# Eight modulation vectors: two ahead of the projection, six in slots between its blocks, each slot's four products on four column groups

## The chip, the cores and the metric

The kernel runs on one core of a Trainium2 chip. The core has a matrix engine (TensorE, PE in the profile; its weight loads are listed as PEld), VectorE (DVE), ScalarE (ACT), GpSimd (POOL), SyncE (SP, which only issues transfers and waits) and 16 DMA engines that move data between main memory and the on-chip memories SBUF and PSUM. TensorE writes only to PSUM, which has eight banks of 128 partitions by 512 fp32 columns. The metric is the device time of one execution, in microseconds (us).

## The reference

An encoder layer for 1280 tokens (1024 of one request, 256 of another), width 1024, all in fp32. What matters here is its beginning:

```
mod  = silu(c) @ w_ada + b_ada            # c: 2 x 1024, w_ada: 1024 x 6144
sh1, sc1, g1, sh2, sc2, g2 = split(mod, 6)
h    = rmsnorm(x, ln1_g) * (1 + sc1) + sh1
proj = h @ w_in                           # 1024 x 2304
... rotary on qa, ka; norm and axial rotary on qb, kb
... attention, output projection with g1, MoE with sh2, sc2, ln2_g, g2
modf = silu(c) @ w_adaf + b_adaf          # 1024 x 2048, used at the very end with lnf_g
```

There are eight modulation vectors of 2 x 1024 (one row for each request). The projection needs only the first two, sh1 and sc1. The six others are used by later stages.

## The kernel before

Each stage is a block in which every engine has an instruction list of its own, with waits on semaphores written out by hand; a barrier stands between stages.

**stage_modulation.** SP loads w_ada and w_adaf as 64 chunks of 128 x 1024 (512 KB each) into a ring of six, and between them the 16 halves of rows of w_in (128 x 1152, 576 KB) into two buffers. TensorE transposes silu(c) into cT once and then multiplies each chunk: the stationary side is 128 x 2 (the two requests), the moving side the chunk, in two products of 512 columns (L252). After eight chunks VectorE adds the bias and, for three vectors, multiplies by a norm weight (L229, L234). GpSimd stores each row to `mods` in main memory (L193). ScalarE rounds each half of w_in to the upper part w_hi (L206), VectorE subtracts for the lower part w_lo (L217). Both parts stay in SBUF for the next stage.

**stage_projection.** Ten tiles of 128 tokens. For each tile: ScalarE squares x (L394), GpSimd raises the mean to the power -1/2 (L370), VectorE makes h (`make_h`, L437 and L440), TensorE transposes it (L514), ScalarE and VectorE split it into an upper and a lower part (L398, L399, L444), and TensorE multiplies it with w_in in five column blocks (L530), four of 512 columns and one of 256, numbered 0 to 4. A block is 24 products, three for each of eight k. The last tile takes the blocks in the order 3, 4, 0, 1, 2. Behind TensorE, ScalarE copies a finished block out of PSUM (L415, L413) and squares blocks 3 and 4 (L420). VectorE does the rotary for blocks 0 and 1 (`rope_a`), the split of the next tile's h in the place of block 2 (`split_lo`), and a norm with axial rotary for blocks 3 and 4 (`norm_b`, L471 to L490), in whose middle GpSimd raises to a power (L382). SP stores the blocks. VectorE's order in a tile is make_h for the next tile, then the blocks in TensorE's order. TensorE's order, which the change adds to, is this:

```python
for n in order(last):
    pe.wait_ge(bank_read[n], t + 1)
    for k in range(KC):
        for a, w in ((hT_hi, w_hi), (hT_hi, w_lo), (hT_lo, w_hi)):
            mm = pe.matmul(pp[n][:, 0:hi - lo], ...)
    mm.then_inc(proj_ready[n], 1)
    if n == 2 and not last:
        transposes(t + 1)
```

On all engines tiles 0 to 5 are a hardware loop of three passes with two tiles each; the rest is written out.

Of the kernel before, what the change touches and what calls it, by code (L numbers as in the profile page):

```python
# [116 lines left out]
def stage_modulation(nc, w_hi, w_lo, c_all, w_ada, b_ada, w_adaf, b_adaf, ln1_g, ln2_g, lnf_g, w_in, mods):  # L117

    NR, NW = 6, 2
    WHALF = IN_COLS // 2  # L120
    NC, NWC = 8 * KC, 2 * KC

    vectors = [(w_ada, b_ada, v * D, {1: ln1_g, 4: ln2_g}.get(v)) for v in range(6)] + [
        (w_adaf, b_adaf, 0, None), (w_adaf, b_adaf, D, lnf_g)]
    scales = [v for v in range(8) if vectors[v][3] is not None]
    with ExitStack() as ctx:
# [4 lines left out]
        cT = m.sb("cT", [P, KC, 2])  # L131
        ident = m.sb("ident", [2, 2])
        bias, norm_w, row = m.sb("bias", [2, 2, D]), m.sb("norm_w", [2, D]), m.sb("row", [2, 2, D])
# [3 lines left out]
                 "scaled", "norm_w_loaded")  # L137
        (c_loaded, silued, id_made, cT_ready, cT_copied, ring_used, hi_ready, lo_ready, row_ready,
         scaled, norm_w_loaded) = (m.sem(n) for n in names)
        ring_loaded, raw_loaded = m.sems("ring_loaded", NR), m.sems("raw_loaded", NW)  # L140
        bias_loaded, row_stored = m.sems("bias_loaded", 2), m.sems("row_stored", 2)
        block = ctx.enter_context(nc.Block())

        @block.sync
        def _(sp):
            sp.dma_start(c_sb[:], c_all).then_inc(c_loaded, 16)

            def load_w_in(n):
# [7 lines left out]
            for n in range(NC):  # L156
                v, k = divmod(n, KC)
                w, _, col, _ = vectors[v]
                if n >= NR:

                    sp.wait_ge(ring_used, n - NR + 1)
                sp.dma_start(ring[:, n % NR, :], w.rearrange("(p k) n -> p k n", k=KC)[:, k, col:col + D]
                             ).then_inc(ring_loaded[n % NR], 16)
                if n % (NC // NWC) == 0:
                    load_w_in(n // (NC // NWC))

        @block.gpsimd
        def _(pool):
            def load_bias(v):
                _, b, col, norm = vectors[v]  # L170
                if v >= 2:

                    pool.wait_ge(row_ready, v - 1)
                pool.dma_start(bias[:, v % 2, :], b[col:col + D].unsqueeze(0).to_broadcast([2, D])).then_inc(bias_loaded[v % 2], 16)
                if norm is not None:
                    if scales.index(v):

                        pool.wait_ge(scaled, scales.index(v))
                    pool.dma_start(norm_w[:], norm[:].unsqueeze(0).to_broadcast([2, D])).then_inc(norm_w_loaded, 16)

            load_bias(0)
            load_bias(1)
# [4 lines left out]
            for v in range(8):  # L187

                if v in scales:
                    pool.wait_ge(scaled, scales.index(v) + 1)  # L190
                else:
                    pool.wait_ge(row_ready, v + 1)
                pool.dma_start(mods[:, v, :], row[:, v % 2, :]).then_inc(row_stored[v % 2], 16)  # L193
                if v + 2 < 8:
                    load_bias(v + 2)
            for b in range(2):
                pool.wait_ge(row_stored[b], 16 * 4)

        @block.scalar
        def _(act):  # L200
            act.wait_ge(c_loaded, 16)
            act.activation(row[:, 0, :], c_sb[:], ACT.Silu).then_inc(silued, 1)
# [6 lines left out]
        def _(dve):  # L209
            dve.wait_ge(cT_ready, 1)  # L210
            dve.tensor_copy(cT[:].rearrange("p k s -> p (k s)"), pc[:, 0:2 * KC]).then_inc(cT_copied, 1)  # L211

            def split_lo(n):
# [3 lines left out]
                dve.tensor_tensor(w_lo[:, k, cols], wraw[:, n % NW, :], w_hi[:, k, cols].bitcast(F32),  # L217
                                  ALU.subtract).then_inc(lo_ready, 1)

            for v in range(8):  # L220
                for n in range(v * NWC // 8, (v + 1) * NWC // 8):
                    split_lo(n)

                dve.wait_ge(ring_used, (v + 1) * KC)
                dve.wait_ge(bias_loaded[v % 2], 16 * (v // 2 + 1))
                if v >= 2:

                    dve.wait_ge(row_stored[v % 2], 16 * (v // 2))
                dve.tensor_tensor(row[:, v % 2, :], pm[v % 2][:], bias[:, v % 2, :], ALU.add).then_inc(row_ready, 1)  # L229
                if v in scales:  # L230

                    dve.wait_ge(row_ready, v + 1)
                    dve.wait_ge(norm_w_loaded, 16 * (scales.index(v) + 1))
                    dve.scalar_tensor_tensor(out=row[:, v % 2, :], in0=row[:, v % 2, :], scalar=1.0, in1=norm_w[:], op0=ALU.add,  # L234
                                             op1=ALU.mult).then_inc(scaled, 1)

        @block.tensor
        def _(pe):
            pe.wait_ge(silued, 1)
            pe.wait_ge(id_made, 2)  # L240
            for k in range(KC):
                mm = pe.transpose(pc[:, 2 * k:2 * k + 2], row[:, 0, k:D:KC], ident[:])
            mm.then_inc(cT_ready, 1)
            pe.wait_ge(cT_copied, 1)
            for n in range(NC):
                v, k = divmod(n, KC)
                pe.wait_ge(ring_loaded[n % NR], 16 * (n // NR + 1))
                if v >= 2 and k == 0:

                    pe.wait_ge(row_ready, v - 1)  # L250
                for j in range(D // HALF):
                    mm = pe.matmul(pm[v % 2][:, j * HALF:(j + 1) * HALF], cT[:, k, :], ring[:, n % NR, j * HALF:(j + 1) * HALF],  # L252
# [3 lines left out]


def stage_projection(nc, w_hi, w_lo, x_all, mods, rope_tab, qn_g, kn_g, q_dram, k_dram, v_dram):
    with ExitStack() as ctx:
        m = Memory(nc, ctx, "prj")  # L260
        x = m.sb("x", [P, 2, D])
        rope = m.sb("rope", [P, 2, 160])
        h = m.sb("h", [P, D])
        hT_hi, hT_lo = m.sb("hT_hi", [P, 2, KC, P], F32R), m.sb("hT_lo", [P, 2, KC, P], F32R)
        stage = m.sb("stage", [P, IN_COLS])
        values = m.sb("values", [P, NHA, VW])
        a1, sh1 = m.sb("a1", [P, D]), m.sb("sh1", [P, D])
        sq, t1 = m.sb("sq", [P, 512]), m.sb("t1", [P, 512])
        t1b = m.sb("t1b", [P, 128])
        gqk = m.sb("gqk", [P, 2, HD])  # L270
# [6 lines left out]
        names = ("const_made", "mods_loaded", "ss_ready", "ms_ready", "rstd_ready", "h_mul", "h_ready", "tp_ready",  # L277
                 "hi_ready", "hT_ready", "reduced", "ms8_ready", "rs8_ready", "dve_own")
        (const_made, mods_loaded, ss_ready, ms_ready, rstd_ready, h_mul, h_ready, tp_ready, hi_ready, hT_ready, reduced,
         ms8_ready, rs8_ready, dve_own) = (m.sem(n) for n in names)  # L280
        x_loaded, rope_loaded = m.sems("x_loaded", 2), m.sems("rope_loaded", 2)
# [5 lines left out]
        LOOPS, LAST = 3, NT - 1  # L287

        def tiles(eng, body, steps=None, per=None):

            with eng.Fori(0, LOOPS) as i:
                if steps:
                    steps.enter(i, per)
                for b in range(2):
                    body(2 * i + b, b, i, 0, False)
                if steps:
                    steps.leave(LOOPS)
            for t in range(2 * LOOPS, NT):
                body(t, t % 2, t // 2, int(t + 1 >= NT0), t == LAST)
# [5 lines left out]
        stores = [(q_dram, 0, 0, 512), (k_dram, 0, 512, 1024), (v_dram, 0, 0, VA), (q_dram, 512, 1536, 2048)]  # L305

        @block.sync
        def _(sp):
# [6 lines left out]
            def load_mods(s):  # L315
                sp.dma_start(sh1[:], mods[s, 0, :].unsqueeze(0).to_broadcast([P, D])).then_inc(mods_loaded, 16)
                sp.dma_start(a1[:], mods[s, 1, :].unsqueeze(0).to_broadcast([P, D])).then_inc(mods_loaded, 16)

            load_x(0, 0)
            load_mods(0)  # L320
            sp.dma_start(gqk[:, 0, :], qn_g[:].unsqueeze(0).to_broadcast([P, HD])).then_inc(mods_loaded, 16)
            sp.dma_start(gqk[:, 1, :], kn_g[:].unsqueeze(0).to_broadcast([P, HD])).then_inc(mods_loaded, 16)
            load_rope(0, 0)
            load_x(1, 1)
            load_rope(1, 1)

            def body(t, b, u, s_next, last):
# [5 lines left out]
                if peeled and t == NT0 - 2:  # L333

                    sp.wait_ge(h_ready, NT0)
                    load_mods(1)
                for n in order(last):
                    if n == 4:
                        sp.wait_ge(staged[4], t + 2)
                        sp.dma_start(k_dram[bass.ts(t, P), WA:WA + 128], stage[:, 2048:2176]).then_inc(stored[4], 16)  # L340
                        sp.dma_start(v_dram[bass.ts(t, P), VA:VA + 128], stage[:, 2176:2304]).then_inc(stored[4], 16)
                        continue
                    dst, c, lo, hi = stores[n]
# [5 lines left out]
                    rows = values[:].rearrange("p h d -> p (h d)") if n == 2 else stage[:, lo:hi]  # L349
                    sp.dma_start(dst[bass.ts(t, P), c:c + hi - lo], rows).then_inc(stored[n], 16)  # L350
# [2077 lines left out]
```

## Time and profile before

| | us |
|---|---|
| median of 3 runs | 1788.64 (1784.96 to 1791.53) |
| the profiled execution | 1788.42 |
| its span, first to last instruction | 1786.5 |
| TensorE busy in the span | 1574.8 |
| mean granted clock of TensorE | 0.934 of full speed |

Busy time is counted for each engine by itself. Records of TensorE overlap: one lasts from its first column to its last result, while the next has already begun, so the distance from start to start is the price of one in a row. The clock is given as a share of 2.4 GHz; it is 1.00 or 0.50 at a time, and a stretch that holds both shows a value between. A line such as `x256 | 111.5, 598 | 0.3 <-DVE` says: 256 instructions, 111.5 us busy in all, 598 ns each on the mean, 0.3 us idle before them, ended by VectorE.

### The profile page before, as it was taken

Reading aid. Unit: us, or ns where it says so; the run is one execution under the profiler, and the core shown is the slowest. Engines: PE = TensorE matmul, PEld = TensorE weight load, DVE = VectorE, ACT = ScalarE, POOL = GpSimd, SP = SyncE. Lnnn points to the kernel's source line nnn. Section 1 sums busy time; section 2 is a strip of 40 time slices with the busy share of each in tenths; the row PEclk is TensorE's granted clock in tenths of the full one; section 3 lists DMA queues with packets and bytes.
Section 4 is the critical chain, followed back from the end, with each engine's and each line's share of the span. In section 5 each row is a group of like instructions: output and inputs, shape, how many; then the busy total and the mean of one; then the engine's idle time right before and its main releaser. Section 6 shows DMA issues by size and latency. Waiting matters only on the chain. (4 is left out here: it accounts for less than half of the span.)

```text
span 1786.5 us, 24637 instructions
## 1 busy us (share of the span) xinstructions
PE 1574.8 (88%) x7910; PEld 1248.9 (70%) x7910; DVE 1140.3 (64%) x1793; ACT 892.8 (50%) x1334; POOL 290.4 (16%) x348
## 2 busy tenths in 40 slices
PE   9969999987899899987489952999999999999954
PEld 1117888877899777776368842788888888888731
DVE  2223344434566588885444446789898998989738
ACT  2111222215566566665222211787878787878721
POOL 0000111112111233332200001101111010100034
PEclk9988999997999899998689975999999999999977
DMA  9961122219711211110342354699999999999755
GB/s 384 395 240 46 65 80 87 69 55 336 190 37 29 61 37 42 49 54 30 132 152 109 112 191 182 211 399 410 405 404 406 404 400 406 407 405 403 272 207 228
DMA packets 154637, 381.02 MB, mean 213 GB/s; under 512 B 34460, under 2 KB 61340, under 8 KB 154564
## 3 DMA queue, kind: packets, MB, share of 16 engines
q1 hardware_dynamic: 141860, 335.88, 51.0%
q0 software_dynamic: 8096, 27.42, 4.1%
q10 hardware_dynamic: 4608, 16.78, 2.3%
q8 instruction: 41, 0.67, 0.2%
q14 instruction: 32, 0.26, 0.0%
HBM read 320.80 MB, written 59.24 MB: 213 GB/s over the span
## 5 line engine op out<-in xcount | busy, mean ns | idle before, releaser
L1960 DVE TENSOR_TENSOR exp_w_lo<-ring_raw,exp_w_hi 128x1024 fp32r<-128x1024 f32 x376 | 438.2, 1221 | 46.6 <-ACT exp_w_hi L1904 42.3
L1904 ACT CAST exp_w_hi<-ring_raw 128x1024 fp32r<-128x1024 f32 x376 | 368.1, 1051 | 52.5 <-PEq L93 30.4
L530 PE MATMUL prj_pp<-in_w_hi,prj_hT_hi 128*128 128x512 f32 (+1 forms) x400 | 149.5, 374 | 2.4 <-DVE prj_hT_lo L444 2.4
L530 PE MATMUL prj_pp<-in_w_lo,prj_hT_hi 128*128 128x512 f32 (+1 forms) x400 | 148.3, 371 | 0.0
L530 PE MATMUL prj_pp<-in_w_hi,prj_hT_lo 128*128 128x512 f32 (+1 forms) x400 | 148.2, 371 | 0.0
L1131 DVE CUSTOM_DVE_ANT_0 gqa_s<-gqa_sc,gqa_zero 128x1024 f32<-128x1024 f32 (+1 forms) x80 | 84.0, 1061 | 56.4 <-PE gqa_sc L1251 39.8
L1093 ACT CAST gqa_p_hi<-gqa_tp 128x512 fp32r<-128x512 f32 x136 | 73.6, 589 | 80.1 <-PE gqa_tp L1267 80.0
L252 PE MATMUL mod_pm<-mod_ring,mod_cT 128*2 128x512 f32 x256 | 111.5, 598 | 0.3 <-DVE mod_cT L211 0.3
L790 DVE CUSTOM_DVE_ANT_0 dil_s<-dil_sc,dil_counts 128x256 f32<-128x256 f32 x144 | 55.4, 422 | 83.2 <-PE dil_sc L870 75.3
L1874 POOL COPY exp_rows<-route_tokens 128x1 int32 (+1 forms) x32 | 35.7, 1116 | 438.9 <-PE exp_txp L2011 438.9
L2027 PE MATMUL exp_pa<-exp_w_hi,exp_xT_hi 128*128 128x512 f32 x256 | 104.8, 409 | 2.4 <-DVE exp_xT_lo L1964 2.4
L2027 PE MATMUL exp_pb<-exp_w_hi,exp_xT_hi 128*128 128x512 f32 x256 | 102.1, 399 | 3.8 <-DVE exp_w_lo L1960 3.8
L2027 PE MATMUL exp_pa<-exp_w_hi,exp_xT_lo 128*128 128x512 f32 x256 | 102.1, 399 | 0.0
L2027 PE MATMUL exp_pb<-exp_w_hi,exp_xT_lo 128*128 128x512 f32 x256 | 101.9, 398 | 0.0
L2027 PE MATMUL exp_pa<-exp_w_lo,exp_xT_hi 128*128 128x512 f32 x256 | 101.8, 398 | 0.0
L2027 PE MATMUL exp_pb<-exp_w_lo,exp_xT_hi 128*128 128x512 f32 x256 | 101.7, 397 | 0.0
L1141 DVE TENSOR_TENSOR gqa_p_lo<-gqa_tp,gqa_p_hi 128x512 fp32r<-128x512 f32 x136 | 87.3, 683 | 1.3 <-ACT gqa_p_hi L1093 1.2
L530 PEld LDWEIGHTS prj_pp<-in_w_hi,prj_hT_hi 128*128 128x128 f32 x400 | 76.2, 190 | 15.3 <-DVE prj_hT_lo L444 2.8
L2038 PE MATMUL exp_py<-exp_w_hi,exp_hT_hi 128*128 128x512 f32 x256 | 84.5, 411 | 2.1 <-DVE exp_hT_lo L1969 2.1
L530 PEld LDWEIGHTS prj_pp<-in_w_hi,prj_hT_lo 128*128 128x128 f32 x400 | 76.0, 190 | 13.0
L530 PEld LDWEIGHTS prj_pp<-in_w_lo,prj_hT_hi 128*128 128x128 f32 x400 | 76.2, 190 | 12.4
L252 PEld LDWEIGHTS mod_pm<-mod_ring,mod_cT 128*2 128x2 f32 x256 | 21.7, 85 | 89.3 <-issue 85.0
(317 smaller groups left out, 3505.7 us busy)
## 6 DMA issues: line engine op xcount, KB each, us to landing
ring_raw<-in_w SPq DMA_DIRECT2D x376, 512.0 KB, 6.0
mod_ring<-in_w_ada SPq DMA_DIRECT2D x48, 512.0 KB, 6.8
y<-exp_y ACTq DMA_DIRECT2D x32, 512.0 KB, 7.1
y<-dil_zeros SPq DMA_DIRECT2D x1, 9728.0 KB, 31.4
mod_wraw<-in_w_in SPq DMA_DIRECT2D x16, 576.0 KB, 7.2
mod_ring<-in_w_adaf SPq DMA_DIRECT2D x16, 512.0 KB, 6.0
prj_x<-in_x_all SPq DMA_DIRECT2D x10, 512.0 KB, 3.6
q<-prj_stage SPq DMA_DIRECT2D x20, 256.0 KB, 2.0
```

What stands on the lines that cost most here:

```text
L252: mm = pe.matmul(pm[v % 2][:, j * HALF:(j + 1) * HALF], cT[:, k, :], ring[:, n % NR, j * HALF:(j + 1) * HALF], start=(k == 0), stop=(k == ...
L530: mm = pe.matmul(pp[n][:, 0:hi - lo], a[:, b, k, :], w[:, k, lo:hi], start=(k == 0 and w is w_hi and a is hT_hi), stop=(k == KC - 1 and a ...
L790: step = dve.tensor_tensor_reduce(s[:, n % 2, x, :], sc[n % 2][:, x * WIN:(x + 1) * WIN], counts[:, table, :], -SCALE, 3e38, ALU.add, ALU. ...
L1093: act.copy(*halves(p_hi, u, hh, half)).then_inc(hi_kept[half], 1)
L1131: step = dve.tensor_tensor_reduce(s[:, n % 2, c], sc[n % 2][:, c], zero[:].to_broadcast([P, w]), -SCALE, 3e38, ALU.add, ALU.min, neg_max[: ...
L1141: dve.tensor_tensor(lo, src, hi.bitcast(F32), ALU.subtract).then_inc(lo_kept[half], 1)
L1874: pool.tensor_copy(rows[:, b:b + 1], tokens[:, bass.ds(e, 1)]).then_inc(rows_ready, 1)
L1904: act.copy(w_hi[:, to, :], src).then_inc(hi_done, 1)
L1960: dve.tensor_tensor(w_lo[:, to, :], raw_at(e, c)[0], w_hi[:, to, :].bitcast(F32), ALU.subtract).then_inc(lo_done, 1)
L2027: mm = pe.matmul(out[:], a[:, b, k, :], w[:, to, r * FE:(r + 1) * FE], start=(k == 0 and w is w_hi and a is xT_hi), stop=(k == KC - 1 and ...
L2038: mm = pe.matmul(py[:, half * HALF:(half + 1) * HALF], a[:, k, :], w[:, to, half * HALF:(half + 1) * HALF], start=(k == 0 and w is w_hi an ...
```

## The change

Stage one makes only the vectors 0 and 1, with a ring of three chunks and three buffers for w_in; it loads all 16 chunks first, then the w_in halves, and among these the first two tiles of x, the tables, and the first `mods` rows for the next stage (class First holds their buffers). The bias is loaded straight into `row`.

The six other vectors are made in the projection stage. Each is cut into four parts of 256 columns, each part into two halves of four k: 48 slots. A slot stands on TensorE behind each projection block (50 blocks, so the last two have none), numbered 5t + the block's place in the tile. Its four products each have 32 stationary columns of cT, of which two are the requests and the others belong to neighbours or padding, and write to partitions 32k to 32k+32 of one PSUM bank. An even slot starts a part, the odd one behind it adds to it. VectorE then copies the 128 x 256 sums to SBUF (`groups`), TensorE multiplies them with a 128 x 2 matrix of ones and zeros (`gather`) that adds the four groups, and VectorE adds the bias (`take_row`). The part's next owner, the even slot two further on, waits for that copy (`grouped`). SP loads the slots' weights (512 KB in 1 KB rows, ring of two), the biases, and stores the rows, all between its stores of blocks. The hardware loop is written out, `stage` loses the 512 columns that it didn't use, and `t1b` becomes a part of `t1`.

```diff
-    NR, NW = 6, 2
+    NR, NW = 3, 3
-    NC, NWC = 8 * KC, 2 * KC
+    NV, NC, NWC = 2, 2 * KC, 2 * KC
...
+            for n in range(NWC):
                 k, half = divmod(n, 2)
                 if n >= NW:
                     sp.wait_ge(lo_ready, n - NW + 1)
                 sp.dma_start(wraw[:, n % NW, :], ...).then_inc(raw_loaded[n % NW], 16)
+                if n == NW:
+                    first.load_tiles(sp, x_all, rope_tab, qn_g, kn_g)
+                if n == NWC - 3:
+                    sp.wait_ge(row_stored, 32)
+                    first.load_mods(sp, mods, 0)
...
+            for v in range(NV):
+                dve.wait_ge(ring_used, (v + 1) * KC)
+                dve.wait_ge(bias_loaded[v], 16)
+                dve.tensor_tensor(row[:, v, :], row[:, v, :], pm[v][:], ALU.add).then_inc(row_ready, 1)
+            dve.wait_ge(row_ready, 2)
+            dve.wait_ge(norm_w_loaded, 16)
+            dve.scalar_tensor_tensor(out=row[:, 1, :], ...).then_inc(scaled, 1)
+            for n in range(NWC):
...
# stage_projection, SP, ahead of the store of block n
                 for n in order(last):
+                    slot = 5 * t + order(last).index(n) + NR
+                    if slot < NSLOT:
+                        load_ring(slot)
+                    slot -= NR + LAG
+                    if slot >= 2 and slot % 2 == 0 and slot <= NSLOT:
+                        store_row(slot // 2 - 1)
+                    if slot >= 2 and slot % 2 == 1 and slot // 2 + 1 < len(PARTS):
+                        load_bias(slot // 2 + 1)
...
# VectorE, ahead of its work on block n
                 for n in order(last):
+                    slot = 5 * t + order(last).index(n)
+                    if slot and slot % 2 == 0 and slot <= NSLOT:
+                        i = slot // 2 - 1
+                        if i:
+                            take_row(i - 1)
+                        dve.wait_ge(ring_used, (i + 1) * KC // KS)
+                        if i:
+                            dve.wait_ge(mod_summed, i)
+                        dve.tensor_copy(groups[:], pm[:, 0:CW]).then_inc(grouped, 1)
...
# TensorE, behind projection block n
+            def modulate(i):
+                if i >= NSLOT:
+                    if i == NSLOT:
+                        sum_groups(len(PARTS) - 1)
+                    return
+                part, c = divmod(i, KC // KS)
+                pe.wait_ge(ring_loaded[i % NR], 16 * (i // NR + 1))
+                if part and c == 0:
+                    pe.wait_ge(grouped, part)
+                for k in range(KS):
+                    mm = pe.matmul(pm[32 * k:32 * k + 32, 0:CW], cT[:, 2 * (c * KS + k):2 * (c * KS + k) + 32], ring[:, i % NR, k, :], start=(c == 0), stop=(c == 1))
+                mm.then_inc(ring_used, 1)
+                if c and part:
+                    sum_groups(part - 1)
+
+            def sum_groups(part):
+                if part == 0:
+                    pe.wait_ge(gather_made, 3)
+                else:
+                    pe.wait_ge(row_ready, part)
+                pe.wait_ge(grouped, part + 1)
+                pe.matmul(pm[0:2, CW:2 * CW], gather[:], groups[:], start=True, stop=True).then_inc(mod_summed, 1)
...
                     if n == 2 and not last:
                         transposes(t + 1)
+                    modulate(5 * t + order(last).index(n))
```

In the projection stage CW is 256, KS is 4, NR and LAG are 2; KC is 8.

## Rows read from the trace of the kernel before

**Rows 1.** Busy time by stretch: length, engines with record counts, clock, DMA share, GB/s.
```profile
0.00:138.60 138.60, 114.50 (x273) 24.20 (x273) 38.32 (x31) 24.03 (x24) 12.46 (x33) 0.93 0.86 332
138.60:396.50 257.90, 257.90 (x1272) 218.83 (x1272) 108.04 (x247) 51.76 (x103) 33.98 (x57) 0.99 0.19 66
```

**Rows 2.** Instructions grouped by line and shape, 0 to 190 us.
```profile
L252 PE MATMUL mod_pm<-mod_ring,mod_cT 128*2 128x512 f32 x256 | 111.5, 598 | 0.3 <-DVE mod_cT L211 0.3
...
L217 DVE TENSOR_TENSOR in_w_lo<-mod_wraw,in_w_hi 128x1152 fp32r<-128x1152 f32 x16 | 21.6, 1348 | 36.7 <-ACT in_w_hi L206 36.7
L206 ACT CAST in_w_hi<-mod_wraw 128x1152 fp32r<-128x1152 f32 x16 | 18.4, 1151 | 87.3 <-DMA mod_wraw<-in_w_in 87.3
...
L229 DVE TENSOR_TENSOR mod_row<-mod_pm,mod_bias 2x1024 f32<-2x1024 f32 x8 | 9.7, 1212 | 42.9 <-PE mod_pm L252 42.9
```

**Rows 3.** DMA issues, 0 to 125 us: count, size, median us to landing.
```profile
mod_ring<-in_w_ada SPq DMA_DIRECT2D x48, 512.0 KB, 6.8
mod_wraw<-in_w_in SPq DMA_DIRECT2D x16, 576.0 KB, 7.2
```

**Rows 4.** DMA issues, 130 to 400 us.
```profile
q<-prj_stage SPq DMA_DIRECT2D x20, 256.0 KB, 2.0
prj_x<-in_x_all SPq DMA_DIRECT2D x8, 512.0 KB, 3.6
```

**Rows 5.** Timeline: start, length, engine, line. First and last products of the modulation.
```profile
5.07 25.30 PE L252 MATMUL mod_pm<-mod_ring,mod_cT 128*2 128x512 f32 x55 [0.27 <-DVE mod_cT L211]
5.88 0.13 PEld L252 LDWEIGHTS mod_pm<-mod_ring,mod_cT 128*2 128x2 f32 x1 [0.72 <-issue]
...
109.61 7.03 PE L252 MATMUL mod_pm<-mod_ring,mod_cT 128*2 128x512 f32 x16
```

**Rows 6.** Timeline of the seam between the two stages.
```profile
117.92 1.21 DVE L234 SCALAR_TENSOR_TENSOR mod_row<-mod_row,mod_norm_w 2x1024 f32<-2x1024 f32 x1
...
123.80 0.33 SPq L310 DMA_DIRECT2D prj_x<-in_x_all  x1
...
127.64 1.06 ACT L394 ACTIVATE prj_h<-prj_x 128x1024 f32<-128x1024 f32 x1 [18.54 <-DMA prj_x<-in_x_all]
...
129.15 0.57 POOL L370 TENSOR_TENSOR prj_rstd<-prj_ms,prj_neghalf 128x1 f32<-128x1 f32 x1
131.53 1.28 DVE L437 SCALAR_TENSOR_TENSOR prj_h<-prj_x,prj_rstd,prj_a 128x1024 f32<-128x1024 f32 x1 [12.40 <-DMA prj_gqk<-in_kn_g]
...
138.59 0.79 PE L530 MATMUL prj_pp<-in_w_hi,prj_hT_hi 128*128 128x512 f32 x1 [2.42 <-DVE prj_hT_lo L444]
```

**Rows 7.** Timeline of TensorE at a tile's end: blocks 3, 4, 0.
```profile
240.63 0.39 PE L530 MATMUL prj_pp<-in_w_hi,prj_hT_lo 128*128 128x512 f32 x1
...
240.85 0.28 PE L530 MATMUL prj_pp<-in_w_hi,prj_hT_hi 128*128 128x256 f32 x1
...
243.72 0.40 PE L530 MATMUL prj_pp<-in_w_hi,prj_hT_hi 128*128 128x512 f32 x1
```

**Rows 8.** Timeline of ScalarE and VectorE at the same tile's end.
```profile
241.05 0.59 ACT L415 COPY prj_stage<-prj_pp 128x512 f32<-128x512 f32 x1 [4.40 <-PE prj_pp L530]
...
247.74 0.69 DVE L490 TENSOR_TENSOR prj_stage<-prj_t,prj_sq 128x512 f32<-128x512 f32 x1
...
251.40 0.29 DVE L490 TENSOR_TENSOR prj_stage<-prj_t,prj_sq 128x128 f32<-128x128 f32 x1
...
253.27 1.23 DVE L440 TENSOR_TENSOR prj_h<-prj_h,prj_sh 128x1024 f32<-128x1024 f32 x1
```

**Rows 9.** TensorE by stretch in later stages: length, busy, clock, DMA share, GB/s.
```profile
1123.00:1126.80 3.80, 0.01 (x1) 1.00 0.46 138
...
1127.40:1130.80 3.40, 3.40 (x10) 0.50 0.84 242
...
719.80:721.30 1.50, 0.07 (x1) 1.00 0.00 0
721.30:725.00 3.70, 3.69 (x25) 1.00 0.18 71
```

More of the change, by code:

```diff
@@ L113, in make_identity, with stage_modulation @@
                       pattern=[[-1, P]], channel_multiplier=1).then_inc(sem, 1)
[L117 to L119 removed]
+def stage_modulation(nc, w_hi, w_lo, cT, first, x_all, c_all, w_ada, b_ada, ln1_g, w_in, rope_tab, qn_g, kn_g, mods):
+    NR, NW = 3, 3
     WHALF = IN_COLS // 2
[L121 to L125 removed]
+    NV, NC, NWC = 2, 2 * KC, 2 * KC
     with ExitStack() as ctx:
@@ L154, in load_w_in @@
                              ).then_inc(raw_loaded[n % NW], 16)
[L156 to L165, printed above, removed]
+                if n == NW:
[3 more added lines that the diff above has]
+                    first.load_mods(sp, mods, 0)
         @block.gpsimd
         def _(pool):
[L169 to L182, printed above, removed]
+            for v in range(NV):
+                pool.dma_start(row[:, v, :], b_ada[v * D:(v + 1) * D].unsqueeze(0).to_broadcast([2, D])).then_inc(bias_loaded[v], 16)
+            pool.dma_start(norm_w[:], ln1_g[:].unsqueeze(0).to_broadcast([2, D])).then_inc(norm_w_loaded, 16)
             pool.memset(ident[:], 0.0).then_inc(id_made, 1)
@@ L186, in _ @@
                                pattern=[[-1, 2]], channel_multiplier=1).then_inc(id_made, 1)
[L187 to L197, printed above, removed]
+            pool.wait_ge(row_ready, 1)
+            pool.dma_start(mods[:, 0, :], row[:, 0, :]).then_inc(row_stored, 16)
+            pool.wait_ge(scaled, 1)
+            pool.dma_start(mods[:, 1, :], row[:, 1, :]).then_inc(row_stored, 16)
+            pool.wait_ge(row_stored, 32)
         @block.scalar
@@ L216, in split_lo @@
                 dve.wait_ge(hi_ready, n + 1)
[L217 to L235, printed above, removed]
+                dve.tensor_tensor(w_lo[:, k, cols], wraw[:, n % NW, :], w_hi[:, k, cols].bitcast(F32), ALU.subtract).then_inc(lo_ready, 1)
         @block.tensor
@@ L286, in stage_projection, with tiles @@
         bank_read = copied[:3] + squared[3:]
[L287 to L298, printed above, removed]
+        LAST = NT - 1
+        PLACE = (slice(0, 512), slice(512, 1024), None, slice(1024, 1536), slice(1536, 1792))
+        vectors = [(w_ada, b_ada, v * D, {4: ln2_g}.get(v)) for v in range(2, 6)] + [(w_adaf, b_adaf, 0, None), (w_adaf, b_adaf, D, lnf_g)]
+        PARTS = [(v, part) for v in range(len(vectors)) for part in range(D // CW)]
+        SCALED = [i for i, (v, _) in enumerate(PARTS) if vectors[v][3] is not None]
+        NSLOT = len(PARTS) * KC // KS
+        ring = m.sb("ring", [P, NR, KS, CW])
+        row, norm_w = m.sb("row", [2, 2, CW]), m.sb("norm_w", [2, CW])
+        groups, gather = m.sb("groups", [P, CW]), m.sb("gather", [P, 2])
+        pm = m.ps("pm", (P, HALF))
+        ring_loaded, bias_loaded = m.sems("ring_loaded", NR), m.sems("bias_loaded", 2)
+        ring_used, row_ready, scaled, norm_w_loaded, row_stored = (
+            m.sem(n) for n in ("ring_used", "row_ready", "scaled", "norm_w_loaded", "row_stored"))
+        gather_made, grouped, mod_summed = m.sem("gather_made"), m.sem("grouped"), m.sem("mod_summed")
+        def tiles(eng, body):
+            for t in range(NT):
                 body(t, t % 2, t // 2, int(t + 1 >= NT0), t == LAST)
@@ L348, in body @@
                         sp.wait_ge(staged[n], t + 1)
-                    rows = values[:].rearrange("p h d -> p (h d)") if n == 2 else stage[:, lo:hi]
-                    sp.dma_start(dst[bass.ts(t, P), c:c + hi - lo], rows).then_inc(stored[n], 16)
+                    rows = values[:].rearrange("p h d -> p (h d)") if n == 2 else stage[:, PLACE[n]]
+                    sp.dma_start(dst[bass.ts(t, P), c:c + w], rows).then_inc(stored[n], 16)
                 if not peeled or t + 2 < NT:
@@ L467, in norm_b @@
                 W = H * HD
-                v = stage[:, BLOCKS[n][0]:BLOCKS[n][0] + W]
+                v = stage[:, PLACE[n].start:PLACE[n].start + W]
                 v3 = v.rearrange("p (h d) -> p h d", d=HD)
@@ L502, in body @@
                         split_lo(t + 1, 1 - b)
-            tiles(dve, body, own, 2 * 8)
+            tiles(dve, body)
+            take_row(len(PARTS) - 1)
         @block.tensor
```

140 lines of the change are left out of this document (97 added, 43 removed).

## The prediction

> **What bounds the kernel now.** I read the page first, then busy time by stretch, the instructions grouped by line, the DMA issues, and last the timeline at the seam and at one tile boundary. The first two stages fill 396.5 us of the 1786.5 us span [rows 1]. In the first TensorE and the DMA engines are both nearly full; in the second TensorE is busy for all of its 257.9 us while VectorE works 108.0 us and the DMA share is 0.19. The change moves TensorE work out of a stage that two resources bound together into one that TensorE alone bounds. So two things have to be priced: how much sooner stage one ends, and what each slot adds to TensorE's unbroken row. The rest of the kernel isn't touched; I leave it as it is.
>
> **Stage one, as it is.** An fp32 product with 512 columns is two records (256 for 128 products) [rows 2]; 16 records in a row take 7.03 us, 0.43 each [rows 5]. A chunk of 1024 columns is four records, 1.72 us, and 64 chunks are 110 us. That is nearly the whole stretch from the first product at 5.07 to the last near 116. The next stage's first projection product starts at 138.59 [rows 6].
>
> **Stage one, after.** (a) 16 chunks in a ring of three. A buffer's round is its landing (3.6 us for 512 KB when little else is moving [rows 4]; 6.8 when the DMA is full [rows 3]; I take 3.8), its products 1.72 and some 0.15 of signals: 5.7 us for three chunks, 1.89 each. The first three chunks start at 5.07 and lose about 1.4 us to the half clock (records 0.81 apart at 5.07 instead of 0.43 [rows 5]), so they end near 11.6; 13 more take 24.6: **36.2**. (b) The split of the projection's weight now waits for the rows: two of 1.21 us behind the last chunk [rows 2, 6], 38.7. The first lower half frees a buffer at 40.1. From there a buffer's round is landing (4.2: 576 KB beside the new x and table loads), the ACT cast 1.15, the VectorE subtraction 1.35 [rows 2], 0.25 of signals: 6.95 us for three of the remaining 13 halves. The fourth ends at 47.0, the sixteenth four rounds later, **75**. (c) Between the last VectorE work (119.13) and the next stage's first DMA lie 4.7 us [rows 6], most of them the landing of a row's store. Now both rows are stored long before; I take 1.5, so 76.5. (d) From the first Square (127.64) to the first product 10.95 us pass, of which 1.8 (129.72 to 131.53) are a wait for the mods and gains loads [rows 6]. These are now issued inside stage one: 9.15, so **85.7**. Saved: 138.6 − 85.7 = **53 us**. Bounds: with no landing to wait for, 16 subtractions run back to back from 38.7 and 67 are saved; with landings of 7.2 as under full load [rows 3], rounds of 10 us, 38.
>
> **The slots on TensorE.** Six vectors by four parts by two halves are 48 slots of four products with 256 columns, and 24 summing products. A 256-column fp32 product is 0.43 by the 512-column records. No row shows products on column groups. Below: all four overlap, 0.43 a slot. Above: one after the other, 1.72, plus a drain into and out of the narrow form, 0.16 each (a 512-column record lasts 0.39 and the next starts 0.23 after it [rows 7]): 2.1. I take 1.1: each product is two records, the second on the same group as its first, so in order only a product's second and its successor's first can overlap; five halves of 0.215 remain out of eight. 48 × 1.1 = **53 us**. The summing products are 0.5 each with their signals, **12 us**.
>
> The Trainium skill (TensorE: Matmul & The Clock Gate, Part 3) has column-packed products start about 4 ns apart and measured 2.38 times for three. By it a slot would be near the lower bound, 0.43. The Trainium skill (TensorEngine Tiling (Array Packing), Key Properties) says that a change of the tiling mode drains TensorE, which speaks for the upper part of my bounds. No run here shows either.
>
> **The new wait.** This is the step that I think decides. Every even slot starts a new part in the same PSUM columns, and so waits for `grouped`: VectorE's copy of the part before. That copy stands in VectorE's queue behind all of its work on the block before. Mostly this is ready, since a block of 512 columns gives VectorE 5.45 us. At two places in every two tiles it isn't. Call P the moment at which TensorE goes from block 3 to block 4 (240.85 [rows 7]).
> - Even tile, block 4. VectorE ends block 3's norm at 248.43 [rows 8], P + 7.6, since the chain runs ScalarE copy and square, reduce, GpSimd's power, then four passes. Then take_row and the copy, 0.35 and 0.4 (1.21 for 1024 columns [rows 2]) and signals, 0.9 in all: P + 8.5. TensorE is there after a slot, a sum and block 4 (2.87 us [rows 7]): P + 1.6 + 2.87. It stands for 4.0 us. This happens at slots 4, 14, 24, 34, 44, and in the last tile, whose order begins with blocks 3 and 4, at slot 46: 6 times, **24 us**.
> - Even tile, block 0 (slots 10, 20, 30, 40). VectorE has first to end block 4's norm (251.69) and the next tile's h (254.50 [rows 8]), P + 13.65, and with the same 0.9, P + 14.55. TensorE has two slots, a sum, block 4 and block 0, 2.7 + 2.87 + 5.45: P + 11.0. It stands for 3.5 us, 4 times, **14 us**.
>
> Behind the waiting slot stand the next projection block and everything that follows on TensorE; nothing else can fill the gap.
>
> **The clock.** After 3.8 us with next to no work the granted clock of the stretch that began with the new products was 0.50 for 3.4 us; after an idle 1.5 us it stayed at 1.00 [rows 9]. Stalls of 3.5 to 4.0 us lie near the first. A stretch of 3.4 us at 1.2 in place of 2.4 GHz loses 1.7 us; I take 8 of 10: **14 us** (bounds 0 and 20).
>
> **What I cost at nothing.** The ring's loads: a slot's 512 KB is asked for when the slot two before is done, at least 8.3 us ahead, against 3.6 us of landing at a DMA share of 0.19 [rows 1, 4]; if SP came 5 us late, the slots would wait in turn. VectorE's 24 copies and additions, about 18 us, lie beside TensorE, except where counted. The unrolled loops and moved columns of `stage` change no duration that I can see. At the end the last row's store comes after the wait for the others: **2 us** [rows 4].
>
> **Sum.** 53 + 12 + 24 + 14 + 14 + 2 = 119 added, 53 saved: +66. The profiled execution took 1788.42 us, its span 1786.5 and 1.9 around it, and it lies 0.2 below the median of 1788.64. So **1854 us**, slower by 3.7%. The stalls soften the unknown slot price, because a dearer slot arrives later at the same VectorE signal: at 0.43 I get 21 + 12 + 48 + 17 + 2 = 100 (+47, 1835), at 2.1 with little clock loss 101 + 12 + 24 + 4 + 2 = 143 (+90, 1878). Stage one moves each by 14 either way.
>
> **Rivals.**
> 1. Full overlap of the four groups, the stalls as above: 1835. For it: distinct groups have nothing in common but the moving side. Against it: the two records of each product. The rule of the Trainium skill named above would give this case. Chance 0.22.
> 2. No overlap, 1.72 a slot: 83 + 12 + 29 + 8 + 2 = 134, so +81, 1869. The one-by-one records of stage one speak for it. 0.14.
> 3. The wait for `grouped` is hidden, with my slot price: 53 + 12 + 2 − 53 = +14, 1802. It needs VectorE's chain behind block 3 to end within about 4.5 us of P; the rows say 7.6. 0.09.
> 4. The other side: overlap at 0.43 and no stalls, 21 + 12 + 2 − 53 = −18, 1770. The mechanism is that TensorE's additions fall under 53 us; with the stalls counted even free slots don't reach this. 0.10.
> My forecast, a middling slot price with the stalls, has 0.40; what is left, 0.05, is no change through errors in stage one.
>
> **Range and chances.** From rival 3 less a little for stage one, to rival 2 and the dear end of the slot: 1812 to 1882, which leaves out rival 4 and most of rival 3. About 0.5%, 9 us, is what a measurement here can tell from no change. Slower by more: the forecast and rivals 1 and 2 with most of rival 3, 0.83. Faster: 0.11. Within: 0.06.
>
> **What the next profile would show.** Right: stage one's VectorE work ends near 75 and the first projection product starts near 86; TensorE's waits name the `groups` copy some ten times with 3 to 5 us each, at the ends of the tiles named, with a half-clock stretch behind most; the products of the slots start closer together than 0.43 us but not together; the projection stretch takes some 375 us instead of 258. Wrong: no TensorE wait for that copy, ring loads as the releaser, or products spaced by a few ns. The prediction fails most simply if stage one saves well over 67 us or the copy is ready in time.

## The result, and the profile after

The changed kernel takes 1862.11 us (median of 4 runs, 1857.77 to 1864.61) against 1789.07 us before (median of 4 runs): ratio 1.0408, 95% interval 1.0378 to 1.0438. It is slower by 4.1%, or 73 us. 1854 us, a range of 1812 to 1882 and a chance of 0.83 for slower had been forecast. The balance below shows that several terms of the sum were wrong and partly cancelled, so that the number came closer than its terms. All windows, waits and rows below are of one profiled execution of each kernel.

Busy time by stretch, in the order stage one, projection, rest:

```profile
0.00:100.30 100.30, 36.31 (x80) 7.22 (x80) 29.11 (x25) 24.03 (x24) 5.23 (x19) 0.71 0.65 217
100.30:471.00 370.70, 328.97 (x1704) 243.06 (x1704) 126.91 (x306) 52.32 (x103) 33.64 (x58) 0.91 0.35 112
471.00:1862.10 1391.10, 1198.54 (x6367) 1002.79 (x6366) 993.96 (x1515) 816.88 (x1207) 243.12 (x258) 0.93 0.62 229
```

Against [rows 1], stage one ends 38.3 us sooner (100.3 for 138.6), the projection is 112.8 us longer (370.7 for 257.9), and the rest is 1391.1 for 1390.0. In the projection TensorE is no longer busy throughout: 328.97 of 370.70. TensorE's list of waits says what for (total us, times, longest):

```profile
PE prj_pm L582 <- DVE prj_groups L551: 41.7, 10, 4.7
```

This is the new wait, ten times and 41.7 us: 26.6 us in six waits behind block 4 and 15.1 us in four behind block 0. One of the six, at the end of an even tile, and in front of it the first of the four, in the timeline (start, length, engine, and in brackets the idle time before and its releaser):

```profile
179.24 1.08 PE L582 MATMUL prj_pm<-prj_ring,in_cT 128*32 128x256 f32 x8 [3.65 <-DVE prj_groups L551]
...
201.98 0.64 PE L582 MATMUL prj_pm<-prj_ring,in_cT 128*32 128x256 f32 x8
...
205.78 0.28 PE L609 MATMUL prj_pp<-in_w_hi,prj_hT_lo 128*128 128x256 f32 x1
210.26 1.08 PE L582 MATMUL prj_pm<-prj_ring,in_cT 128*32 128x256 f32 x8 [4.21 <-DVE prj_groups L551]
...
211.87 0.63 PE L609 MATMUL prj_pp<-in_w_lo,prj_hT_hi 128*128 128x512 f32 x1
212.29 0.63 PE L609 MATMUL prj_pp<-in_w_hi,prj_hT_lo 128*128 128x512 f32 x1
```

VectorE in the same place:

```profile
203.21 0.69 DVE L500 TENSOR_REDUCE prj_ss<-prj_sq 128x8 f32<-128x512 f32 x1 [5.06 <-ACT prj_sq L449]
205.93 0.69 DVE L504 TENSOR_TENSOR prj_stage<-prj_stage,prj_rs 128x512 f32<-128x512 f32 x1 [2.03 <-POOL prj_rs L411]
...
208.77 0.69 DVE L519 TENSOR_TENSOR prj_stage<-prj_t,prj_sq 128x512 f32<-128x512 f32 x1
209.38 0.40 DVE L525 TENSOR_TENSOR prj_row<-prj_row,prj_pm 2x256 f32<-2x256 f32 x1
209.71 0.41 DVE L551 COPY prj_groups<-prj_pm 128x256 f32<-128x256 f32 x1
```

TensorE leaves block 3 at 201.98 and is done with block 4 at about 206.05. The copy stands behind the last pass of block 3's norm (208.77) and the row's addition, and the slot starts at 210.26. VectorE itself stood idle for 2.03 us in the middle of that norm, while GpSimd raised to a power. Behind the wait the records of 512 columns lie 0.43 us apart (211.87 to 212.29) until about 215.3, elsewhere 0.23. The stretches say that this is the granted clock, 0.50 (1.2 of 2.4 GHz) behind the idle 4.21 us:

```profile
210.20:215.40 5.20, 5.14 (x18) 3.49 (x19) 3.97 (x9) 0.61 (x2) 1.60 (x4) 0.50 0.64 195
215.40:218.00 2.60, 2.60 (x13) 2.12 (x12) 0.00 (x0) 0.00 (x0) 0.00 (x0) 0.96 0.68 198
```

It is so behind all ten waits: over the 10 us from the end of each, the clock is between 0.70 and 0.85 (TensorE alone; the lowest and the highest):

```profile
253.98:263.98 10.00, 10.00 (x43) 0.70 0.53 154
328.69:338.69 10.00, 10.00 (x48) 0.85 0.76 234
```

What these ten stretches lack to 1.00 adds up to 23.8 us.

At full clock and without a wait, a slot with a summing product behind it and one without look like this:

```profile
218.66 0.40 PE L609 MATMUL prj_pp<-in_w_hi,prj_hT_lo 128*128 128x512 f32 x1
218.98 0.64 PE L582 MATMUL prj_pm<-prj_ring,in_cT 128*32 128x256 f32 x8
219.44 0.59 PE L594 MATMUL prj_pm<-prj_groups,prj_gather 128*2 128x256 f32 x2
219.96 0.50 PE L609 MATMUL prj_pp<-in_w_hi,prj_hT_hi 128*128 128x512 f32 x1
...
225.35 0.39 PE L609 MATMUL prj_pp<-in_w_hi,prj_hT_lo 128*128 128x512 f32 x1
225.67 0.64 PE L582 MATMUL prj_pm<-prj_ring,in_cT 128*32 128x256 f32 x8
226.24 0.50 PE L609 MATMUL prj_pp<-in_w_hi,prj_hT_hi 128*128 128x512 f32 x1
226.58 0.40 PE L609 MATMUL prj_pp<-in_w_lo,prj_hT_hi 128*128 128x512 f32 x1
```

From a slot's start to the summing product behind it 0.46 us pass (218.98 to 219.44), for four products of two records each. All that a lone slot adds is more: 0.89 instead of 0.23 from the record before it to the one behind (225.35 to 226.24), and 0.34 instead of 0.23 to the next (226.58). That is 0.66 + 0.11 = 0.77 us. A summing product adds 0.41 (1.30 from 218.66 to 219.96, against 0.89).

Stage one, in the timeline and in the DMA issues up to 125 us:

```profile
44.13 1.21 DVE L199 TENSOR_TENSOR mod_row<-mod_row,mod_pm 2x1024 f32<-2x1024 f32 x1 [19.46 <-PE mod_pm L222]
...
87.54 2.78 DVE L208 TENSOR_TENSOR in_w_lo<-mod_wraw,in_w_hi 128x1152 fp32r<-128x1152 f32 x2 [2.88 <-ACT in_w_hi L187]
93.28 1.28 DVE L466 SCALAR_TENSOR_TENSOR prj_h<-in_x,prj_rstd,in_a 128x1024 f32<-128x1024 f32 x1 [2.97 <-POOL prj_rstd L399]
...
100.34 0.80 PE L609 MATMUL prj_pp<-in_w_hi,prj_hT_hi 128*128 128x512 f32 x1 [2.42 <-DVE prj_hT_lo L473]
```

```profile
mod_wraw<-in_w_in SPq DMA_DIRECT2D x16, 576.0 KB, 7.1
mod_ring<-in_w_ada SPq DMA_DIRECT2D x16, 512.0 KB, 4.4
```

The chunks are done at 44.1 (36.2 had been forecast), the last subtraction ends at 90.3 (75), and the first projection product comes at 100.34 (85.7). The landings grew: a median of 4.4 for the 3.8 that I took, and of 7.1 for 4.2.

**The balance,** in us, from the two traces:

| term | predicted | measured | from |
|---|---|---|---|
| stage one ends sooner | −53 | −38.3 | stretches |
| 48 slots | +53 | +37 | 48 × 0.77 |
| 24 summing products | +12 | +10 | 24 × 0.41 |
| waits for the copy | +38 | +41.7 | waits |
| half clock behind them | +14 | +24 | the ten stretches; experiments 1 and 2 |
| the rest of the kernel | +2 | +1.1 | stretches |
| sum | +66 | +75.5 (spans: +75.6) | |

### The profile page after: what moved, and what is told of

Its sections match the earlier page's. It is cut to its first block and busy times, and to the rows that moved or that the text cites. A ratio compares the mean times of both kernels' runs of the same rounds, so it can differ in the third digit from the quotient of the medians.

```text
span 1862.1 us, 25071 instructions
## 1 busy us (share of the span) xinstructions
PE 1563.8 (84%) x8150; PEld 1253.1 (67%) x8150; DVE 1150.0 (62%) x1845; ACT 893.2 (48%) x1334; POOL 282.0 (15%) x334
## 5 line engine op out<-in xcount | busy, mean ns | idle before, releaser
L609 PE MATMUL prj_pp<-in_w_hi,prj_hT_hi 128*128 128x512 f32 (+1 forms) x400 | 162.3, 406 | 2.4 <-DVE prj_hT_lo L473 2.4
L609 PE MATMUL prj_pp<-in_w_lo,prj_hT_hi 128*128 128x512 f32 (+1 forms) x400 | 155.8, 390 | 0.0
L609 PE MATMUL prj_pp<-in_w_hi,prj_hT_lo 128*128 128x512 f32 (+1 forms) x400 | 155.1, 388 | 0.0
L444 ACT COPY prj_stage<-prj_pp 128x512 f32<-128x512 f32 (+1 forms) x40 | 21.3, 533 | 225.5 <-PE prj_pp L609 225.5
L609 PEld LDWEIGHTS prj_pp<-in_w_hi,prj_hT_hi 128*128 128x128 f32 x400 | 80.5, 201 | 40.7 <-issue 24.3
L609 PEld LDWEIGHTS prj_pp<-in_w_hi,prj_hT_lo 128*128 128x128 f32 x400 | 80.1, 200 | 15.0
L609 PEld LDWEIGHTS prj_pp<-in_w_lo,prj_hT_hi 128*128 128x128 f32 x400 | 80.7, 202 | 13.4
L2118 PE MATMUL exp_py<-exp_w_lo,exp_hT_hi 128*128 128x512 f32 x256 | 80.9, 397 | 0.0
```

The lines of the kernel that those rows point to most:

```text
L444: act.copy(stage[:, PLACE[n]], pp[n][:, 0:hi - lo]).then_inc(copied[n], 1)
L609: mm = pe.matmul(pp[n][:, 0:hi - lo], a[:, b, k, :], w[:, k, lo:hi], start=(k == 0 and w is w_hi and a is hT_hi), stop=(k == KC - 1 and a ...
L2118: mm = pe.matmul(py[:, half * HALF:(half + 1) * HALF], a[:, k, :], w[:, to, half * HALF:(half + 1) * HALF], start=(k == 0 and w is w_hi an ...
```

## The experiments

The theory after the result: the change is slow because the copy of the groups stands behind the norm in VectorE's queue; the waits themselves and the clock that falls behind them cost some 65 us together, the slots less. The rivals: the slots' thin products lower the clock by themselves; the slots are dear and the waits hide it; stage one is limited by bytes, so its share can't be had back.

The kernel before was timed again beside the experiments: 1791.96 us (median of 13) beside 1 to 4, 1789.75 (median of 11) beside 5 to 7. Medians of different series can thus differ by some 3 us for no reason of the kernels; the traces are compared beside them.

**1. The copy taken early.** VectorE takes the groups inside the norm of block 3 or 4, right after the reduce, where it would wait for GpSimd's power; elsewhere in its old place.

```diff
+            def take_groups(slot):          # the same lines as before, once for each slot
+                if slot and slot % 2 == 0 and slot <= NSLOT and slot not in taken:
...
# norm_b, behind the reduce
+                take_groups(5 * t + order(last).index(n) + 1)
...
                 for n in order(last):
                     slot = 5 * t + order(last).index(n)
-                    if slot and slot % 2 == 0 and slot <= NSLOT:
-                        ...
+                    take_groups(slot)
```

> VectorE takes the finished groups earlier: behind a norm block it does so while it waits for GpSimd's power, in place of after the norm. Same instructions, same waits. If the ten waits of TensorE for the groups copy (41.7 us) and the half clock behind them (about 26 us) are what the slots cost beyond their products: no wait of TensorE over 1 us for that copy, the clock 1.00 all through the projection, and about 1794 us (1786 to 1802), level with the kernel before. If something else stands behind that wait (the ring's loads, or VectorE itself late): the waits change their name and the time stays above 1830.

Measured: 1796.07 us (median of 10), ratio to the kernel before 1.0028, interval 1.0006 to 1.0051. That is 66 us less than the changed kernel, and 0.3% above the kernel before, within the 0.5% called no change, though the interval lies above 1. No wait for the groups is left in the list of waits. In VectorE's timeline the copy fits where it had stood idle:

```profile
185.34 0.69 DVE L500 TENSOR_REDUCE prj_ss<-prj_sq 128x8 f32<-128x512 f32 x1 [5.08 <-ACT prj_sq L449]
185.94 0.40 DVE L526 TENSOR_TENSOR prj_row<-prj_row,prj_pm 2x256 f32<-2x256 f32 x1
186.27 0.41 DVE L544 COPY prj_groups<-prj_pm 128x256 f32<-128x256 f32 x1
188.06 0.69 DVE L505 TENSOR_TENSOR prj_stage<-prj_stage,prj_rs 128x512 f32<-128x512 f32 x1 [1.39 <-POOL prj_rs L411]
```

The wait for GpSimd is 1.39 us there instead of 2.03. The projection products (first and last start stand behind the durations), and the stretch:

```profile
L616 PE MATMUL prj_pp<-in_w_hi,prj_hT_hi x400: 278/388/793, 95.9 to 400.5; 128*128 128x512 f32 x107, 128*128 128x256 f32 x27
...
L616 PE MATMUL prj_pp<-in_w_hi,prj_hT_lo x400: 276/394/628, 97.0 to 400.9; 128*128 128x512 f32 x107, 128*128 128x256 f32 x27
```

```profile
100.30:401.00 300.70, 300.70 (x1693) 224.59 (x1691) 124.25 (x301) 52.44 (x103) 34.19 (x56) 1.00 0.43 138
```

The clock is 1.00 although the slots are all there, so thin products alone didn't lower it here. From first to last product it is 305.0 us, 47 more than before [rows 1], which is what the 48 slots and 24 sums cost (37 + 10). The changed kernel takes 370.5 for the same (100.3 to 470.8). Of the difference, 65.5, the waits are 41.7; the other 23.8 are what the stretches behind the waits lack in clock.

**2. The gaps filled.** Where the wait had been, TensorE runs 18 products into a buffer that nobody reads. This adds work and takes none away.

```diff
+                    if i % 10 in (0, 4) or i == 46:
+                        t = i // 5
+                        pe.wait_ge(hT_ready, min(t + 1 + int(i % 10 == 4), NT))
+                        for _ in range(18):
+                            pe.matmul(tp[:, 0:HALF], hT_hi[:, t % 2, 0, :], w_hi[:, 0, 0:HALF], start=True, stop=True)
```

> In the ten places where TensorE waits for the groups copy it first does 18 products more into PSUM columns that nobody reads (about 4.1 us at full clock), so the wait is as long as before but TensorE isn't idle. If the idle gaps are what halves the clock: 1.00 all through the projection, and about 1837 us, 25 less than the changed kernel. If the thin slot products are what halves it: the half-clock stretches stay, and the time is 1860 or more.

Measured: 1839.02 us (median of 4), ratio 1.0267, interval 1.0243 to 1.0291; 23 us faster than the changed kernel, by work that nobody needs. Wait, filling and stretch:

```profile
PE prj_pm L586 <- DVE prj_groups L551: 1.3, 3, 0.4
```

```profile
196.50 4.28 PE L583 MATMUL prj_tp<-in_w_hi,prj_hT_hi 128*128 128x512 f32 x18
```

```profile
100.30:450.00 349.70, 342.87 (x1874) 257.65 (x1872) 124.06 (x301) 52.87 (x104) 33.05 (x56) 1.00 0.37 119
```

The ten fillings take 42.8 us, about as long as the waits had been, and the clock stays at 1.00. From first to last product it is 348.8 us (95.3 to 444.1), 21.7 less than in the changed kernel, although fillings and remaining waits are 2.4 us longer than its waits: 24.1 us for the clock, as in experiment 1. So it was the gaps that halved the clock, and the loss behind them is over half of the gaps themselves.

**3. The next stage's loads later.** In stage one the loads of x, the tables and the mods go behind the last half of w_in.

```diff
-                if n == NW:
+                if n == NWC - 1:
                     first.load_tiles(sp, x_all, rope_tab, qn_g, kn_g)
-                if n == NWC - 3:
                     sp.wait_ge(row_stored, 32)
                     first.load_mods(sp, mods, 0)
```

> In stage one the loads of x, the tables and the mods go behind the last w_in half in place of among them. If these loads are what stretches the w_in rounds: the last subtraction ends near 83 in place of 90.3, and the first Square waits some 4 us for x; in all 1857 to 1862. If three buffers with their landings set the pace by themselves: the subtractions end near 88 to 90 all the same and the late x adds 4: 1864 to 1867.

Measured: 1861.89 us (one run), no different from the changed kernel. Its end of stage one:

```profile
81.57 1.36 DVE L207 TENSOR_TENSOR in_w_lo<-mod_wraw,in_w_hi 128x1152 fp32r<-128x1152 f32 x1 [2.63 <-ACT in_w_hi L186]
87.02 1.28 DVE L465 SCALAR_TENSOR_TENSOR prj_h<-in_x,prj_rstd,in_a 128x1024 f32<-128x1024 f32 x1 [4.09 <-DMA in_a<-mods]
```

The subtractions end at 82.9 and not at 90.3, which by the expectation would mean that the loads in between stretch the rounds. But the runs of experiments 1, 2, 4 and 5 have the changed kernel's stage one too, and there the subtractions end at 85.3 to 86.7 and the first product comes at 95.9, 95.3, 96.8 and 95.7: the profiled run of the changed kernel is a late one. Against those, this order ends the subtractions 2 to 4 us sooner, gives back some 1 us in a wait for the mods (4.09 us, where the changed kernel waits 2.97 for GpSimd), and has the first product 1 to 3 us sooner (94.1). So the loads in between explain a few of the 10 to 12 us by which those runs miss the forecast of 75; from one run this is weak evidence.

**4. One column group.** The four products of a slot accumulate on one group, in the same order of work; VectorE's copy and the summing product read 32 partitions.

```diff
-                    mm = pe.matmul(pm[32 * k:32 * k + 32, 0:CW], ..., start=(c == 0), stop=(c == 1))
+                    mm = pe.matmul(pm[0:32, 0:CW], ..., start=(c == 0 and k == 0), stop=(c == 1 and k == KS - 1))
...
-                pe.matmul(pm[0:2, CW:2 * CW], gather[:], groups[:], start=True, stop=True)
+                pe.matmul(pm[0:2, CW:2 * CW], gather[0:32, :], groups[0:32, :], start=True, stop=True)
```

> The four products of a slot add up on one column group; the summing product then has 32 partitions. If the four groups overlap and one group can't: a slot takes 1.75 us in place of 0.55, 58 us in all, of which the stalls take up some 17 to 25: about 1895 to 1905 us. If the products of a slot cost the same wherever they are put: 1862.

Measured: 1896.44 us (one run), 34 us over the changed kernel. A slot and the waits:

```profile
154.60 0.40 PE L609 MATMUL prj_pp<-in_w_hi,prj_hT_lo 128*128 128x512 f32 x1
154.93 1.91 PE L582 MATMUL prj_pm<-prj_ring,in_cT 128*32 128x256 f32 x8
156.77 0.51 PE L609 MATMUL prj_pp<-in_w_hi,prj_hT_hi 128*128 128x512 f32 x1
157.12 0.40 PE L609 MATMUL prj_pp<-in_w_lo,prj_hT_hi 128*128 128x512 f32 x1
...
163.38 1.91 PE L582 MATMUL prj_pm<-prj_ring,in_cT 128*32 128x256 f32 x8
165.22 0.59 PE L594 MATMUL prj_pm<-prj_groups,prj_gather 32*2 32x256 f32 x2
```

```profile
PE prj_pm L582 <- DVE prj_groups L551: 22.7, 10, 3.3
```

The products take 1.84 us (163.38 to 165.22) where four groups take 0.46. In all a slot adds 1.94 + 0.12 = 2.06 us (154.60 to 156.77, and on to 157.12) against 0.77: 48 × 1.29 = 62 us more. Only 34 arrive, since the later slot finds the copy nearer: the waits fall from 41.7 to 22.7, and with them the clock's loss. Six of the ten waits are still 2.8 to 3.3 us long, and over the 10 us behind them the clock is 0.71 to 0.87; the four others are 1.0 to 1.4 us long, and behind them it stays at 1.00. One of each kind (behind waits of 2.83 and 1.42 us):

```profile
217.73:227.73 10.00, 10.00 (x37) 0.84 0.49 154
265.87:275.87 10.00, 10.00 (x43) 1.00 0.47 154
```

The six lack 10.9 us in sum, where the ten of the changed kernel lack 23.8.

**5. Both, early copy and one group.** Edits 1 and 4 together, so that the slots' price stands without waits.

> The early taking of the groups, and the four products of a slot on one column group (they accumulate there, and the summing product reads that one group). It separates the worth of the four column groups from the stalls. Own theory: 48 slots of 1.84 us instead of 0.46 us add 66 us to the 1796 us of the early variant: 1862 us (1855 to 1868), with no wait for groups. Rival: a part of the longer slot is hidden or the stalls come back; then under 1850 or above 1875 us.

Measured: 1858.91 us (one run). No wait for the groups; the stretch is unbroken:

```profile
100.00:460.00 360.00, 360.00 (x1672) 249.77 (x1671) 125.16 (x295) 52.13 (x103) 33.29 (x56) 1.00 0.37 114
```

It is 63 us over the early copy alone, as 48 × 1.29 = 62 says. The 66 expected counted the products and not what a slot costs beyond them, the way into and out of the narrow form: 0.31 us on four groups and 0.22 on one.

**6. Deeper rings in stage one.** Six chunk buffers in place of three (three of them borrowed from the next stage's x and work tile), five buffers for w_in, its first five halves between the chunks; x and the tables behind half 9, the mods behind half 12.

```diff
-    NR, NW = 3, 3
+    NR, NW = 6, 3
...
+        ring = [own_ring[:, i, :] for i in range(3)] + [first.x[:, 0, :], first.x[:, 1, :], first.a1[:]]
+        bufs = [wraw[:, i, :] for i in range(3)] + [flat[:, i * WHALF:(i + 1) * WHALF] for i in range(2)]
...
+                if n in (6, 8, 10, 12, 14):
+                    load_w_in((n - 6) // 2)
+            for n in range(5, NWC):
+                load_w_in(n)
```

> Stage one alone is changed: six chunk buffers instead of three (the next stage's x tile pair and its first work tile lend three), the w_in halves are loaded through five buffers, the first five of them between the chunks, and x, the tables and the modulation loads go behind half 9 and half 12. Own theory: stage one is paced by buffers that come free only after their consumers, not by bytes, so with deeper rings the projection's first product moves from 100 us to about 65 us and the time to about 1827 us (1820 to 1838), the ten waits of the projection unchanged at about 42 us. Rival: the transfers set the pace themselves; then the first product comes at 85 us or later and the time stays at 1847 us or above.

Measured: 1837.8 us (median of 4), ratio 1.0261, interval 1.0228 to 1.0295. The first product comes at 72.87, and the last subtraction ends at 62.74:

```profile
61.38 1.36 DVE L212 TENSOR_TENSOR in_w_lo<-mod_ring,in_w_hi 128x1152 fp32r<-128x1152 f32 x1
```

```profile
0.00:62.00 62.00, 31.46 (x72) 6.50 (x72) 24.54 (x21) 20.77 (x18) 3.28 (x11) 0.81 0.86 326
```

The changed kernel's stage one, for comparison (chunks, then w_in; DMA share and GB/s stand last):

```profile
0.00:44.00 44.00, 34.28 (x72) 5.65 (x72) 1.48 (x3) 3.71 (x4) 2.77 (x10) 0.97 0.70 231
44.00:91.00 47.00, 0.09 (x1) 0.00 (x0) 23.88 (x18) 17.05 (x15) 0.52 (x1) 0.50 0.62 213
```

With the shallow rings the DMA engines were 0.70 and 0.62 busy at 231 and 213 GB/s: waiting for buffers, not bytes, set most of the pace. With the deeper ones they are 0.86 busy at 326, which is the share of stage one before [rows 1]. That transfers now set much of it, and that this is why the first product comes at 73 and not at the 65 of the expectation and 24 us are won and not 35, is argued and not tested. Nor does this run tell apart the depth of the rings and the earlier start of w_in among the chunks. The ten waits are there as before (41.7 us).

**7. Early copy and deeper rings.** Edits 1 and 6 together.

> The two edits together: VectorE takes the groups inside the norm block (no wait for groups left) and the deeper rings of stage one. Own theory: the two gains add, 66 us of the first (1862 to 1796) and about 35 us of the second, so about 1760 us (1750 to 1772), some 1.7% under the kernel before. Rival: the earlier projection meets a ring or a wait that the later one did not, and the time stays within 0.5% of the kernel before (1780 to 1800 us).

Measured: 1777.78 us (median of 6) against 1789.75 for the kernel before: ratio 0.9919, interval 0.9894 to 0.9943. It is faster than the kernel before by 0.8%, little but clear of the interval, and than the changed kernel by 4.5%. The stretch of the projection behind its first 6.6 us:

```profile
79.00:379.00 300.00, 300.00 (x1689) 224.03 (x1687) 124.25 (x301) 52.39 (x103) 34.12 (x56) 1.00 0.45 138
```

No ring and no copy is waited for there. It misses its expectation by 18 us: 11 of them are the deeper rings' smaller gain. The rest of this trace, from 379.0 to 1776.4, is 1397.4 us where the changed kernel has 1391.1. From the last projection product on, the other eight traces take 1390 to 1395 us for this part, which no edit touches; so some of the 6 us is scatter between executions, and the cause stays open.

## Why the prediction was right

**The new wait was the step that decides, as said.** Ten waits were named with their slots and 3 to 5 us each; ten of 4.2 us on the mean came, at exactly those slots and for the reason given. Of the mechanism at block 4, the slot was to start 8.5 us behind block 3; it did so 8.3 us behind (201.98 to 210.26). Experiment 1 shows that the place of the copy in VectorE's queue is the whole cause of the waits: moved by a few instructions, it makes TensorE wait nowhere.

**The price of a slot failed, in its middle value.** "Five halves of 0.215 remain out of eight" is wrong; 1.1 us was taken and 0.77 measured. The eight records of a slot take 0.46 us, the lower bound (0.43) with 0.03 on it. That is the price of two records (experiment 4: eight on one group in 1.84 us, 0.23 each), so the four groups ran side by side with both records of each product. The way into and out of the narrow form, 0.31 in all, is real, and only the upper bound had it. The mechanism was that of rival 1, full overlap with the waits as above; its 1835 lies 27 us too low. The Trainium skill (TensorE: Matmul & The Clock Gate, Part 3, Measured speedup vs the span model) puts a pack of column tiles at one product's duration and some 4 ns for each further tile; with 0.43 for one, that is an estimate of 0.44, and the trace agrees with 0.46. The Trainium skill (TensorEngine Tiling (Array Packing), Key Properties) says that a change of the tiling mode drains TensorE; the lost 0.31 us agree with that, but no run here separates the drain from other causes. The two terms, slots and sums, were 18 us too dear together.

**Stage one was mis-sized.** The terms "I take 3.8" and "I take 4.2" for a landing were too small (4.4 and 7.1, the latter about the bound of 7.2 that I had kept for the range; 4.1 to 4.5 and 5.6 to 6.9 in the four other runs with this stage one). In the trace a buffer's round is 7.1 us for a chunk where 5.7 was taken (the last 13 chunks from 13.1 to 44.1), and 9.0 for a half of w_in where 6.95 was taken (the last twelve from 54.4 to 90.3). The first three chunks ended at 13.1 and not at 11.6: their slow records lasted longer. The prediction called these the half clock, but the clock granted from 5 to 11 us is listed as 1.00; why they are slow stays open. The step itself, a ring whose round sets the pace, fits experiment 6: deeper rings, with w_in begun among the chunks, moved the first product by 27 us, or by some 23 against the four other runs. The saving of 38.3 lies at the lower bound of 38; in those four it is 42 to 43 (first product at 95.3 to 96.8).

**The clock was mis-sized.** Eight stretches of 1.7 us loss were counted, 14 in sum, and the outer bound of 20 was too low: 24. All ten waits had a stretch at half clock behind them, and they lost 2.4 us each on the mean, 1.5 to 3.0. For each the 3.4 us of [rows 9] was taken; behind the gap of 4.21 us above, the half clock lasted about 5 us, a loss of 2.6.

**Costed at nothing, and nothing.** The ring's loads aren't in the list of waits, VectorE's additions delay nothing where they don't stand before a slot, and the rest of the kernel changed by 1.1 us.

**The rivals.** The wait hidden (rival 3, 1802) is what experiment 1 made: 1796. Full overlap without waits (rival 4, 1770) is that same experiment: the groups do overlap, and yet it isn't faster than before, because slots and sums cost 47 us and not the 33 counted there, and stage one gives 43 in that run and not 53. No overlap (rival 2, 1869; 1878 with the dear slot) is what experiment 4 made, in one run: 1896. Had that been true, the range would have missed it, by the dear slot mostly through stage one and the clock. So it is luck that the forecast came within 8 us of the median: 18 us too much for slots and sums stood against 15 us of stage one that were not saved, 10 too little for the clock and 4 for the waits. That the kernel would be slower, and through which wait, was not luck.

## What to carry to other kernels

When work is moved into an engine's full stage, look at the wait that the handover adds, and where in the other engine's queue its signal stands: here two instructions of 0.4 us, some places too far back, cost 66 us, and a hole of 2 us in which that engine waits for a third one took them for nothing. A gap in TensorE's row has to be priced with the slower clock behind it, here with 24 us for 42 us of gaps. When a ring is made shallower, its landing time should be taken from a stretch with a like load, and the sum be worked out with the longer landing too; deeper rings, with the loads begun earlier, were worth 24 us here, with the DMA engines then 0.86 busy.

## What was not expected of the hardware

Four fp32 products of 256 columns with 32 stationary columns each, two records a product, took 0.46 us on four column groups and 1.84 us on one: 4.0 times. Ten gaps of 4.2 us on the mean cost 24 us by the clock, over half of their own length, and 18 useless products in each gap won 23 us back. With the slots on one column group, six waits of 2.8 to 3.3 us had the half clock behind them and four of 1.0 to 1.4 us had not.
